# A hybrid encoder step: the adds of the RMS norms' squares move from VectorE to GpSimd, and ScalarE's squares from a PSUM bank to SBUF

**Profiler page.** How to read it: one execution, slowest core, us unless ns; L and a number is a source line. 1 busy time by engine, 2 the same in 40 slices (tenths; PEclk the granted TensorE clock), 3 DMA queues, 4 the chain that set the end, 5 groups by cost and what they waited for, 6 DMA issues and landing times.

```text
span 2408.2 us, 41191 instructions
## 1 busy us (share of the span) xinstructions
PE 2339.0 (97%) x16389; PEld 2165.7 (90%) x16389; DVE 1645.2 (68%) x2432; ACT 1092.2 (45%) x1922; POOL 388.6 (16%) x296
## 2 busy tenths in 40 slices
PE   8999999999999999999999998999999999899997
PEld 8999999999977878999987787999998787899997
DVE  7655766466875568678786556876787556767766
ACT  4533434233534345445544335554463534545543
POOL 0400455464443000000023100000003400000000
PEclk9999999999999999999999999999999999999998
DMA  4223455565632346766753235677673223566774
GB/s 159 76 81 99 180 215 213 189 228 202 236 126 69 98 131 222 234 199 199 237 204 99 77 99 180 200 234 235 199 267 134 64 88 112 193 213 198 234 229 168
DMA packets 149166, 410.38 MB, mean 170 GB/s; under 512 B 17520, under 2 KB 17872, under 8 KB 144880
## 3 DMA queue, kind: packets, MB, share of 16 engines
q1 hardware_dynamic: 136752, 349.71, 44.7%
q10 hardware_dynamic: 12224, 58.04, 6.5%
HBM read 349.65 MB, written 58.13 MB: 169 GB/s over the span
## 4 chain that ended last, share of the span: by engine, by line
PE 83%; DVE 9%; ACT 4%; issue 2%; DMA 1%; POOL 0%; SPq 0%; DVEq 0%; ACTq 0%; POOLq 0%
PE prod L512 45%; PE auxB L731 7%; PE auxB L733 6%; PE auxB L732 6%; PE prod L731 5%; PE prod L733 5%; PE prod L732 5%; DVE wring L1185 1%; PE auxB L512 1%; ACT n7H L776 1%; PE auxA L614 1%; DVE wm L1185 1%; DVE n7L L1185 1%; ACT wm L776 1%; ACT zt L776 1%
## 5 line engine op out<-in xcount | busy, mean ns | idle before, releaser
L512 PE MATMUL prod<-nH,wm 128*128 128x272 f32 (+1 forms) x3104 | 719.3, 333 | 7.9 <-DVE nL L1219 7.9
L512 PEld LDWEIGHTS prod<-nH,wm 128*128 128x128 f32 x3104 | 498.4, 189 | 68.0 <-DVE wm L1185 8.1
L776 ACT ACTIVATE wm<-raw 128x1024 fp32r<-128x1024 f32 x232 | 235.4, 1015 | 635.0 <-PE prod L512 628.8
L512 PE MATMUL prod<-nL,wm 128*128 128x272 f32 (+1 forms) x1552 | 438.8, 331 | 0.0
L776 ACT ACTIVATE wring<-rawq 128x512 fp32r<-128x512 f32 x492 | 307.2, 629 | 286.3 <-PE auxB L733 175.0
L1185 DVE TENSOR_TENSOR wring<-rawq,wring 128x512 fp32r<-128x512 f32 x492 | 334.6, 685 | 102.6 <-PE auxB L733 79.5
L1185 DVE TENSOR_TENSOR wm<-raw,wm 128x1024 fp32r<-128x1024 f32 x232 | 305.9, 1319 | 87.5 <-ACT wm L776 86.8
L512 PE MATMUL prod<-midH,wm 128*128 128x272 f32 (+1 forms) x1664 | 336.6, 313 | 7.8 <-DVE wm L1185 6.2
L512 PEld LDWEIGHTS prod<-nL,wm 128*128 128x128 f32 x1552 | 263.9, 189 | 26.6 <-issue 0.5
L512 PEld LDWEIGHTS prod<-midH,wm 128*128 128x128 f32 x1664 | 253.2, 188 | 28.2 <-DVE wm L1185 8.6
L731 PE MATMUL auxB<-n7H,wring 128*128 128x256 f32 x768 | 220.8, 288 | 26.2 <-ACT zt L776 14.4
(11 more groups left out here) (173 smaller groups left out, 4542.1 us busy)
## 6 DMA issues: line engine op xcount, KB each, us to landing
raw<-weights SPq DMA_DIRECT2D x200, 512.0 KB, 3.5
wring<-weight_split SPq DMA_DIRECT2D x180, 512.0 KB, 4.0
rawq<-weights SPq DMA_DIRECT2D x288, 256.0 KB, 4.2
rawq<-weight_sums SPq DMA_DIRECT2D x204, 256.0 KB, 4.1
weight_split<-wsplit ACTq DMA_DIRECT2D x20, 1536.0 KB, 5.8
weight_sums<-wsum ACTq DMA_DIRECT2D x12, 1024.0 KB, 5.4
raw<-weights SPq DMA_DIRECT2D x32, 320.0 KB, 2.9
y<-hT ACTq DMA_DIRECT2D x12, 512.0 KB, 2.8
```

Source lines behind the costliest of these rows:

```text
L512: ins = nc.tensor.matmul(out[:, s, 0:hi - lo], lhs, rhs[:, lo:hi], start=first, stop=last)
L776: return nc.scalar.activation(out, in_, ACT.Copy, scale=scale)
```

**Timings so far.**

| what | value |
|---|---|
| median of 3 runs | 2408.82 us (2407.18 to 2414.46) |
| profiled execution, its own time | 2410.06 us |
| span in its trace | 2408.2 us |
| TensorE matmul (PE) busy | 2339.0 us, 97% |
| VectorE (DVE) busy | 1645.2 us, 68% |
| ScalarE (ACT) busy | 1092.2 us, 45% |
| GpSimd (POOL) busy | 388.6 us, 16% |
| chain that ended last | PE 83%, DVE 9%, ACT 4%, issue 2% |
| DVE adds to `acc` from the PSUM bank | 48 of median 680 ns, and 8 first ones of 680 ns |

**Reference program.**

```python
def _rmsnorm(x, g):
    xf = x.astype(jnp.float32)
    y = xf * lax.rsqrt(jnp.mean(xf * xf, axis=-1, keepdims=True) + RMS_EPS)
    return (y * g.astype(jnp.float32)).astype(x.dtype)

h = x + merge(pool_branch(n), attention(n)) @ w_out      # n = _rmsnorm(x, norm_mix) @ w_in, split
h = h + square(relu(_rmsnorm(h, norm_mlp) @ w_up)) @ w_down
y = _rmsnorm(h, norm_final)
```

**Change tried.** GpSimd takes over the adds of the norms h of blocks 1 to 3, x of blocks 2 and 3, and f (final) of blocks 1 and 2. ScalarE writes their squares to two SBUF places by turns, and a square now waits for the add two before it. The final norm of block 3 stays on VectorE and in the PSUM bank. The squares of x wait for the last low part of the up phase (`s_L2`) since their places lie in `zt`, and the first copy of the next up phase waits for the last add of x.

```diff
+        sq_out = place("sq_out", [P, 2, TB], m_tail)
+        sq_x = place("sq_x", [P, 2, TB], at_z)
+        sq_f = place("sq_f", [P, 2, TB], n_tail + 24 * CMAX)
+
+        def pool_adds(kind, b):
+            return (kind == "h" and b > 0) or (kind == "x" and b > 1) or (kind == "f" and 0 < b < NB - 1)
+
         def squares_bank(kind, b):
-            return (kind == "h" and b > 0) or (kind == "x" and b > 1) or (kind == "f" and b > 0)
+            return kind == "f" and b == NB - 1
 
         def squares(kind, b, k):
...
+            if pool_adds(kind, b):
+                return acc if k == 0 else {"h": sq_out, "x": sq_x, "f": sq_f}[kind][:, k % 2, :]
             return sq[:, k % 2, :]
...
             def square(kind, b, k, src):
                 at = norms.index((kind, b))
-                if squares_bank(kind, b):
+                if squares_bank(kind, b) or pool_adds(kind, b):
                     if k == 0:
                         wait(act, s_sum, *norms[at - 1])
-                    if k >= 2:
+                    if squares_bank(kind, b) and k >= 2:
                         wait(act, s_acc, kind, b, k - 1)
+                    if pool_adds(kind, b) and k >= 3:
+                        wait(act, s_acc, kind, b, k - 2)
...
                 elif q > 0:
                     wait(act, s_L2, b, q - 1, j + 2)
+                    if (q, j) == (1, 0) and b + 1 < NB:
+                        wait(act, s_acc, "x", b + 1, KD - 1)
...
                     if k == 2:
                         act.wait_ge(x_in, 16 + 128 * b)
+                        wait(act, s_L2, b, q, PAIRS - 1)
                     square("x", b + 1, k // 3, xT)
...
                     tt(z(j, 2, 3), z(j, 1, 2), z(j, 0, 1), ALU.subtract).then_inc(s_gT1.sem, 1)
-                    add_square("h", b, pos)
                     wait(dve, s_gH2, b, j)
...
                 tt(z(j, 7, 8), z(j, 6, 7), z(j, 5, 6), ALU.add).then_inc(s_gT4.sem, 1)
-                add_square("h", b, pos)
                 wait(dve, s_gH5, b, j)
...
-                if q == 0 and b + 1 < NB and k % 3 == 0 and 1 < k // 3 <= KD:
-                    add_square("x", b + 1, k // 3 - 1)
...
-                    if k == at:
+                    if k == at and b == NB - 1:
                         add_square("f", b, n)
...
+                if b > 0:
+                    for norm in (("h", b), ("x", b + 1), ("f", b)) if b + 1 < NB else (("h", b),):
+                        for k in range(1, KD):
+                            wait(pool, s_sq, *norm, k)
+                            if k > 1:
+                                wait(pool, s_acc, *norm, k - 1)
+                            tt(acc[:, 0:TB], acc[:, 0:TB], squares(*norm, k), ALU.add).then_inc(s_acc.sem, 1)
```

**Effect.** New time over old: 1.0076, so slower.

The changed kernel takes 2428.97 us (median of 4 runs, 2428.11 to 2429.91) against 2408.26 us of the kernel before beside it: a ratio of 1.0076, 95% interval 1.0062 to 1.0091. The medians lie 20.7 us apart. The ratio, which is not the quotient of the two medians (1.0086), gives 18.3 us. The profiled execution took 2428.11 us, with a span of 2426.3 us against 2408.2, which is 18.1 us. The loss is clear, but its size is known to a few us only: single runs of the kernel before lie up to 7.3 us apart.

The account below looks back on a forecast made before the run. TensorE, busy 97% of the span, was taken as the bound, waiting in the out stage on a loop through VectorE and ScalarE. Hold-ups of 15 us less 2 us gained leave about 13 us: 2421 us, range 2404 to 2437.

Parts of the forecast that it names:

- The freed adds are worth nothing in the out stage: Out stage: the add runs while VectorE would wait for ScalarE anyway; at most 0.1 us per tile gained, some 2 us over 24 tiles.
- GpSimd comes up behind the weight split and holds up the n7 sums: Out stage: GpSimd's add follows VectorE's weight split, then delays the sums for n7, on the loop, by up to 1.29 us.
- The size: Out stage hold-up: about 7 tiles in each of 3 blocks, at some 0.7 us on average, give 15 us.
- the 13 us that I forecast: Whole kernel: net loss of about 13 us, from 15 us of hold-ups less 2 us gained.
- In the down phases the conflict is absorbed: Down phases: the conflict of GpSimd and VectorE should be absorbed by splits made eight tokens ahead.
- The strongest way to the other side: GpSimd fits its adds into VectorE's gaps; the freed 0.68 us per tile shortens the loop, about 2404 us; no own chance given.

**Why the prediction was right, and what it had too small.**

The main cause: in the out stage, GpSimd's add of two SBUF operands holds up VectorE's next operation of two SBUF operands (the first of the sums that make n7, the normed operand of the next products), from 0.42 to 1.51 us, six times in each of three blocks, on the loop from which TensorE gets its weights. 18 times 1.09 us is 19.6 us; measured were 18.3 us by the ratio, 20.7 us between the medians and 18.1 us between the traces. With the adds of h alone on GpSimd the kernel was slower by a ratio of 1.0070 (the whole change: 1.0076); with GpSimd's same adds merely held until VectorE had written the low part of the tile, 1.0010.

- *The freed adds are worth nothing in the out stage: right.* In the kernel before, VectorE made its 0.68 us add where it then still idled 0.74 us for ScalarE's high part. After, it idles 1.34 us there instead. With the adds on GpSimd but held, VectorE is busy 1629.8 us instead of 1645.2, and the kernel is no faster. I allowed a gain of 2 us; there was none.
- *GpSimd comes up behind the weight split and holds up the n7 sums: right, mechanism and place.* In the trace of the changed kernel, in one tile of block 1, GpSimd's add stands ready at 873.83 us, VectorE's split ends at 874.49, and GpSimd gets its turn ahead of VectorE's next operation, which ends 0.27 us after the add. The Trainium skill has the rule behind such a hold-up ("SBUF — State Buffer", sections "Who interferes with whom" and "Summary: rules for kernel authors"): a VectorE instruction with two SBUF inputs contends with a GpSimd instruction that reads SBUF, and the one that comes second is blocked fully. The runs agree: with a GpSimd add of 16 columns the sum took 0.44 us, with 512 columns 1.51; and a residual add with one operand in PSUM ran beside GpSimd's add in its usual 0.68 us.
- *The size: this is the term that was mis-sized.* I put the hold-up at 0.7 us on average for seven tiles in a block, as a mean between VectorE keeping its turn and losing it. It lost it every time but on the last tile: 1.09 us for six tiles, 6.5 us a block instead of 4.9. Three blocks make 19.6 us instead of 15, and the 2 us of gain that I took off did not come in the out stage, so the 13 us that I forecast should have been 19.6; the ratio gives 18.3. The timing repeats from tile to tile, since in all 18 tiles ScalarE's square ends inside a weight split of VectorE. A mean over two outcomes was therefore the wrong picture: the price was nearly the full one or nothing. Which of the two, the rows of the kernel before did not show.
- *In the down phases the conflict is absorbed: right.* There GpSimd's adds stretch some of VectorE's 492 splits of token weights, from 0.68 us to as much as 1.79 (before, the longest took 0.69). But splits are made eight tokens ahead, and with x and f on GpSimd and h back on VectorE the kernel took 2412.06 us against 2412.48 of the kernel before.
- *The strongest way to the other side*, GpSimd fitting its adds into VectorE's gaps for 2404 us, did not happen by itself. When it was forced by one wait, the loss went, but there was no gain: the loop through ScalarE is as long as before (44.4 us for the eight residual adds). The price of this way was not consistent either: 0.68 us on each of 24 tiles would be 16 us, and 2404 us is a gain of 4.

TensorE's granted clock is an effect in the out stage. In block 1 the changed kernel shows 0.83 of full speed from 880 to 890 us and 0.66 from 900 to 910 (from 901.7 to 906.7 it is 0.50, the lower of the two levels), behind its longer waits; before, both stretches were at 1.00 and a 0.83 came at 930 to 940. This is not what makes the stage longer: its residual adds, which VectorE makes, span 6.5 us more in every block, which is the six hold-ups, and from the last of them to the inversion of the norm of h it is 15.8 us instead of 15.4 in block 1 and 15.4 as before in blocks 2 and 3. With the adds held, the mean is back at 0.994 (before 0.995).

Behind the out stage it may count. Between the inversions of the h and the x norms, blocks 1 and 2 take 290.6 us before and 289.1 and 289.3 us after, 2.8 us won back together. I had put that down to VectorE's freed adds of x, and that is wrong: with the adds of h alone moved it is 289.1 and 289.2 as well, and with the adds of h back on VectorE and those of x on GpSimd it is 289.3 in block 1 but 290.6 in block 2. What goes along with it in every trace is where the low clock falls. In the stretch from 20 to 25 us behind the inversion of h the granted clock is 0.66 to 0.70 in all five cases of 290.6 us, and TensorE has 20 to 22 matmuls there; in all seven cases of 289.1 to 289.4 us it is 1.00, with 33 to 37 matmuls. No run moved the low clock alone, so this cause is not shown. The out stages' 19.5 us less these 2.8 leave 16.7; the other 1.4 us of the 18.1 between the traces are several smaller shifts.

**What to carry to other kernels.**

An operation that runs in an engine's wait is free; moved to another engine it can stop being free, if the two engines must take turns at its operands. Before moving work from VectorE to GpSimd, look at what VectorE runs at the moment when GpSimd's operands become ready, and whether it has two operands in SBUF: where that is an operation on the critical loop, nearly the whole of GpSimd's operation is added to the loop (here 1.09 of 1.29 us). A wait that sends GpSimd into a gap of VectorE, or beside an operation that reads PSUM, takes that cost away (here 1.0076 to 1.0010).

**What the runs showed of the hardware that was not expected.**

- A blocked operation's span holds its wait: VectorE's sum shows 1.51 us instead of 0.42, GpSimd's add 1.81 us instead of 1.29, and an add of 16 columns 0.74 us, of which VectorE's split still ran for the first 0.67. So VectorE's busy time stayed at 1646.6 us though 49 adds had left it.
- Once GpSimd stood waiting during VectorE's split, it got the next turn, though VectorE's following operation had nothing else to wait for: in 18 of 18 cases by the durations of the n7 sums (1.50 to 1.52 us each).
